# A two-layer hybrid block on one core: the next head's first transpose and its key product take other places in the order

### Which function is being tuned?

```python
def gated_delta_rule(q, k, v, g, beta, state):
    ...
    gc = jnp.cumsum(g, axis=-1)
    decay = jnp.exp(jnp.where(tril, gc[..., :, None] - gc[..., None, :], -jnp.inf))
    kb = k * beta[..., None]
    lmat = jnp.where(strict, jnp.einsum('nbhid,nbhjd->nbhij', kb, k) * decay, 0.0)
    tmat = lmat + jnp.eye(DN_CHUNK, dtype=F32)
    sol = lax.linalg.triangular_solve(tmat, rhs, left_side=True, lower=True, unit_diagonal=True)
    ...
    def step(s, xs):
        attn_n, u_n, w_n, qg_n, kd_n, gl_n = xs
        v_new = u_n - jnp.einsum('bhcd,bhde->bhce', w_n, s)
        o = jnp.einsum('bhcd,bhde->bhce', qg_n, s) + jnp.einsum('bhij,bhje->bhie', attn_n, v_new)
        s = s * gl_n + jnp.einsum('bhcd,bhce->bhde', kd_n, v_new)
        return s, o
```

### Which lines change?

In TensorE's order the first three of the six matmuls of weight eighth 6 no longer stand between `join_w6(i)` and `make_kk(n)`: `make_kk(n)` follows `join_w6(i)` at once, and all six matmuls of the eighth come behind it, ahead of `join_x6(i)`. In VectorE's order `turn_first(n, 0)` moves from behind `scan_vo(i, 2)` to behind `scan_s(i, 1)`, so that it stands ahead of `scan_r(i, 2)`, a tap of the convolution, `scan_vk(i, 2)` and `scan_vo(i, 2)`. No instruction is added or removed, and no wait.

```diff
-            def v_eighth(h, v, e, bank, k0=0, k1=2):
+            def v_eighth(h, v, e, bank):
                 s = kqv_at(h) + 4 + 2 * v + e // 4
-                if e % 4 == 0 and k0 == 0:
+                if e % 4 == 0:
                     wait_lo(pe, s)
-                products(s, 2 * (e % 4) + k0, 2 * (e % 4) + k1, bank[:, :], 0, T, e == 0 and k0 == 0, e == 7 and k1 == 2)
+                products(s, 2 * (e % 4), 2 * (e % 4) + 2, bank[:, :], 0, T, e == 0, e == 7)
...
                     turn_k(n)
                     v_eighth(n, 0, 5, PB)
                     join_w6(i)
-                    v_eighth(n, 0, 6, PB, 0, 1)
                     make_kk(n)
-                    v_eighth(n, 0, 6, PB, 1, 2)
+                    v_eighth(n, 0, 6, PB)
                     join_x6(i)
                     make_kq(n)
                     v_eighth(n, 0, 7, PB)
...
                 if more:
                     conv_v(n, 1, PA, 0, 2)
                 scan_s(i, 1)
+                if more:
+                    turn_first(n, 0)
                 scan_r(i, 2)
                 if more:
                     conv_v(n, 1, PA, 2, 3)
                 scan_vk(i, 2)
                 scan_vo(i, 2)
-                if more:
-                    turn_first(n, 0)
                 scan_s(i, 2)
                 if more:
                     conv_v(n, 1, PA, 3, 5)
```

### What did one profiled run look like?

The page is one execution under the profiler, slowest core; times in us unless marked ns, Lnnn a source line. Parts: engine busy times, 40 slices in busy tenths (PEclk is TensorE's granted clock), DMA queues, the critical chain, the costliest instruction groups (busy, mean ns, idle before and its releaser), DMA issues.

```text
span 2542.3 us, 59556 instructions
## 1 busy us (share of the span) xinstructions
PE 2414.5 (95%) x26092; PEld 1988.9 (78%) x26092; DVE 1062.6 (42%) x2211; ACT 1132.7 (45%) x2034; POOL 1186.0 (47%) x653
## 2 busy tenths in 40 slices
PE   6899999999999978899999999999999999996997
PEld 1377777777777856788888888888888888885997
DVE  1222333222240045555555554555555555553322
ACT  3423332323342235544664456544664456542443
POOL 3233333333335555466545664466545664460553
PEclk9999999999999987999999999999999999998999
DMA  9754455444444222133223332233223332325663
GB/s 398 275 187 166 179 201 208 181 183 174 176 172 157 91 83 94 60 101 109 93 86 108 101 109 77 102 101 109 93 86 109 103 108 76 102 77 206 193 190 117
DMA packets 98915, 352.15 MB, mean 139 GB/s; under 512 B 10720, under 2 KB 15200, under 8 KB 96224
## 3 DMA queue, kind: packets, MB, share of 16 engines
q1 hardware_dynamic: 98656, 348.34, 38.8%
HBM read 336.11 MB, written 12.19 MB: 137 GB/s over the span
## 4 chain that ended last, share of the span: by engine, by line
PE 66%; POOL 16%; DVE 6%; issue 4%; ACT 4%; DMA 3%; SPq 0%; POOLq 0%; DVEq 0%; ACTq 0%
PE bank L550 8%; PE bank L552 8%; PE bank L551 8%; POOL wl L401 7%; PE bank L819 5%; PE bank L713 5%; PE bank L715 4%; PE bank L714 4%; PE bank L526 3%; POOL scratch L2128 3%; POOL scratch L2148 3%; PE bank L1126 2%; PE bank L1127 2%; PE bank L1128 2%; DVE scratch L1764 2%
## 5 line engine op out<-in xcount | busy, mean ns | idle before, releaser
L401 POOL TENSOR_TENSOR wl<-raw,wh 128x1024 fp32r<-128x1024 f32 x214 | 518.9, 2435 | 662.7 <-ACT wh L396 662.7
L713 PE MATMUL bank<-hh,wh 128*128 128x512 f32 (+1 forms) x1040 | 411.7, 396 | 22.7 <-POOL hl L2118 17.8
L342 POOL TENSOR_TENSOR wl<-raw,wh 128x1024 fp32r<-128x1024 f32 x85 | 208.1, 2461 | 418.9 <-ACT wh L337 418.8
L550 PE MATMUL bank<-hh,wh 128*128 128x512 f32 x960 | 385.2, 401 | 7.4 <-DVE hl L1611 3.7
L715 PE MATMUL bank<-hh,wl 128*128 128x512 f32 (+1 forms) x1040 | 385.5, 371 | 0.0
L714 PE MATMUL bank<-hl,wh 128*128 128x512 f32 (+1 forms) x1040 | 384.5, 370 | 0.4 <-issue 0.4
L552 PE MATMUL bank<-hh,wl 128*128 128x512 f32 x960 | 375.5, 391 | 0.0
L551 PE MATMUL bank<-hl,wh 128*128 128x512 f32 x960 | 374.9, 391 | 0.0
L396 ACT ACTIVATE wh<-raw 128x1024 fp32r<-128x1024 f32 x233 | 246.2, 1058 | 267.6 <-PE bank L755 121.5
L713 PEld LDWEIGHTS bank<-hh,wh 128*128 128x128 f32 x1040 | 199.7, 192 | 61.9 <-POOL hl L2118 15.2
L550 PEld LDWEIGHTS bank<-hh,wh 128*128 128x128 f32 x960 | 180.8, 188 | 63.2 <-issue 14.7
(11 more groups left out here) (273 smaller groups left out, 4425.5 us busy)
## 6 DMA issues: line engine op xcount, KB each, us to landing
raw<-w_in SPq DMA_DIRECT2D x259, 512.0 KB, 3.5
raw<-w_ada SPq DMA_DIRECT2D x123, 512.0 KB, 6.1
raw<-w_out SPq DMA_DIRECT2D x84, 512.0 KB, 3.7
scratch<-w_ada SPq DMA_DIRECT2D x69, 512.0 KB, 6.0
scratch<-keep_g SPq DMA_DIRECT2D x16, 1024.0 KB, 6.5
scratch<-w_in SPq DMA_DIRECT2D x23, 512.0 KB, 6.9
scratch<-xT SPq DMA_DIRECT2D x2, 4096.0 KB, 12.5
keep_y<-scratch SPq DMA_DIRECT2D x30, 256.0 KB, 2.3
```

Source lines behind the costliest of these rows:

```text
L342: eng.tensor_tensor(fl[h % SPLIT], ring[ring_slot("half", h)], fh[h % SPLIT].bitcast(F32), ALU.subtract)\
L401: eng.tensor_tensor(buffers(s)[1], raw[:, s % RAW, :], buffers(s)[0].bitcast(F32), ALU.subtract)\
L550: pe.matmul(ps, w[:, k * P:(k + 1) * P], hhv[:, kk, :], start=first and k == 0, stop=False)
L713: pe.matmul(ps, w[:, k * P:(k + 1) * P], hhv[:, kk, t0:t1], start=first and k == k0, stop=False)
```

### How long did it take before?

| | |
|---|---|
| median of 3 runs | 2544.08 us (2543.77 to 2545.11) |
| the profiled execution, its time and its span | 2544.08 us, 2542.3 us |
| TensorE matmuls busy | 2414.5 us (95%) |
| VectorE busy | 1062.6 us (42%) |
| ScalarE busy | 1132.7 us (45%) |
| GpSimd busy | 1186.0 us (47%) |
| granted TensorE clock, share of full speed | 0.98 |

### What happened to the run time?

Slower: a run takes 4.1% more time than it did.

The kernel with the change took 2652.35 us in the median (2649.08 to 2656.89), against 2544.6 us for the kernel before: 1.0412 times as long, with a 95% interval of 1.0395 to 1.0431. That is 108 us slower; 59 us were forecast.

The account below looks back on a forecast made before the run. TensorE was taken as the head loop's limit: 4.26 us of new wait less 0.48 us won back, net 3.8 us a head, about 57 us for 15 heads, 59 with hand-overs, giving 2603 us, likely between 2584 and 2624.

Parts of the forecast that it names:

- A stand of 4.75 us: VectorE, at the next head's first transpose, from 1673.67 until GpSimd finishes the tile it reads at 1678.42 us.
- a new wait of 4.26 us: TensorE at the products reading the residual of scan step 2: residual ends at 1681.24, products had started at 1676.98 us.
- the key product's move is worth nothing: Key product three matmuls earlier: no gain; a possible wait for the key's square sums is swallowed by the later wait.
- the reason given: GpSimd, with the same run of work ahead of it, sets the later wait's end, so an earlier TensorE delay is swallowed.
- TensorE's 0.48 us of waiting for a split weight would be won back: TensorE's wait at 1680.82 us goes, as GpSimd gets ahead; 0.48 us a head gained.
- the transpose and mask take 1.69 us in the new place: VectorE: from the transpose's start to the mask's end, 1.69 us as in the old place (1679.35 to 1681.04).
- the upper end of its range: 2624 us for the kernel, if the mask is slowed as at times, or TensorE's waits cost it clock.
- the lower end: 2584 us for the kernel, if the mask runs quicker with GpSimd beside it.
- TensorE's matmuls behind the wait run as before: Head loop after the new wait: no term for slower matmuls in the net; lost clock only a high-end reason.
- The sum: Per head, the new TensorE wait of 4.26 us less 0.48 us won back, net 3.8 us.
- 3.8 us a head: Net loss in the head loop, for 15 heads about 57 us, put at 59 with hand-overs between engines.

### Why the prediction had the cause right and the size wrong

The change made the kernel 108 us slower (2652.35 against 2544.6 us), and the main cause is the transpose's new place. VectorE works in order, and the first transpose of the next head now stands ahead of the residual of scan step 2. It needs a tile of GpSimd that comes 4.2 us after VectorE gets there, so VectorE stands, the residual comes late, and TensorE, the limit of the loop, waits 4.38 us a head at the scan products that read it. The matmuls behind that wait then run for a while at half the clock, which costs another 2.7 us a head. With this part alone the kernel took 2653.4 us, all of the loss; with the key product's move alone it took 2545.52 us, no change.

Point by point:

- **That VectorE would stand for the tile, and TensorE behind it: right.** A stand of 4.75 us and a new wait of 4.26 us were forecast. With the whole change they are 4.2 and 4.38 us; with the transpose's move alone 4.8 and 4.9 us. That 4.26 came so near to 4.38 is partly luck, as two misses nearly cancel: the transpose and the mask took 0.85 us longer than forecast, and TensorE came to the products later because it had already waited 0.49 us at the key product, which the forecast of 4.26 us did not take off.
- **That the key product's move is worth nothing: right, and beside the transpose's move for the reason given.** It makes TensorE wait 0.49 us a head for the key's square sums. Beside the transpose's move that is swallowed by the later wait at the scan products, whose end GpSimd sets: with the transpose's move alone, the later wait was 8.7 us longer in sum. GpSimd's run of work up to the awaited tile took 27.4 us before and after, in both with one pause of 0.17 us. With the key product's move alone, it takes the place of TensorE's wait for a split weight (7.1 us in sum before), and the time stays.
- **That TensorE's 0.48 us of waiting for a split weight would be won back: right.** It is gone from TensorE's waits with the whole change, and with either part alone.
- **That the transpose and mask take 1.69 us in the new place: too low.** They take 2.5 us, 2.06 of them the mask. The forecast had a slowed mask only as a reason for the upper end of its range, and for the lower end a mask that runs quicker with GpSimd beside it; it runs slower there. The mask meets a weight split of GpSimd, which starts in the moment in which the awaited tile is done, and the mask ends about 0.2 us behind the estimated end of that split. In its old place the mask began 1.4 us into a split, met a shorter rest of it and took 1.22 us, and there too it ended about 0.2 us behind the split's estimated end. With the split held back until the mask was done, the mask took 0.43 us, TensorE's wait fell to 2.7 us a head, and the kernel took 2616.14 us. The Trainium skill, in "SBUF — State Buffer", section "SBUF: two separate sides", calls the port pair that the two engines share "an exclusive lock, not a bandwidth split", held for a whole instruction by the one that starts first, when VectorE's instruction has two inputs in SBUF and GpSimd's reads SBUF too. By that the mask, whose two inputs lie there, would have to wait for the end of the split, and the trace agrees (in one head, mask from 1556.48 to 1558.54, split from 1555.92 to about 1558.3).
- **That TensorE's matmuls behind the wait run as before: wrong, and this is the step that failed.** The sum took only idle time: 4.26 us less 0.48 us. A slower clock stood in the prediction only as a reason for the upper end of the range, and the sum put it at nothing. In one head read from the trace TensorE is granted 1.00 of its clock while it works without a gap, and 0.50 behind the wait for some five microseconds; the mean over a head, 1.00 before, is 0.96 in 13 of the 14 full heads and 0.98 in one. The scan products and what follows up to the end of the state products take 6.05 us, where the same matmuls took 3.35 us before. With matmuls that nothing uses put into the wait, so that TensorE stood only 0.8 us, the clock stayed at 1.00, the stretch took 3.45 us, and an undisturbed head took 86.0 us instead of 88.2 to 88.8. So about 2.7 us a head, 15 x 2.7 = about 40 us of the 108, are the price of the clock. The time with these matmuls was 2631.37 us, only 21 us below that of the change: other heads took up to 90.3 us there, some with pauses of TensorE whose cause stays open. So the 40 us rest on the stretch and on the undisturbed heads. The Trainium skill, in "TensorE: Matmul & The Clock Gate", section "Part 1: The HAM clock gate (the "warmup" mystery)", says that TensorE's gate grants either 1.2 or 2.4 GHz by how busy the engine has just been; the trace agrees, with a granted clock of 0.50 in the rows behind the wait and 1.00 ahead of it.

The sum as the runs have it, for a head: 4.38 us of waiting at the scan products, 0.49 us at the key product, 0.48 us won back at the weight product, and 2.7 us of slower clock: 7.1 us, for 15 heads 106 us of the 108 measured. The forecast had 3.8 us a head: of what it lacked, 2.7 us are the clock and 0.6 us the idle time, which is 4.4 us a head and not 3.8.

### What carries over to other kernels?

Before an instruction with a wait moves ahead in an in-order engine's program, compare the time at which its input is there with the time at which the engine would now reach it, and then look for what stands behind it: here a transpose that nobody needed soon held up a residual that TensorE needed next. A wait of TensorE can cost more than its length, since the matmuls behind it can run at half the clock: here 4.4 us of waiting cost about 7 us. Read that price from the windows of a trace, or work out the time both with it and without it, instead of keeping it for the edge of a range. The length of an instruction holds for its place: ask what the neighbour engine does at the new place. For a VectorE mask like this one, which met a split of GpSimd, count the rest of that split.

### What did the runs show of the hardware that was not expected?

- A mask of 128x256 elements on VectorE takes 0.43 us with GpSimd quiet and 2.06 us when a GpSimd split of 2.4 us begins just ahead of it; it ends about 0.2 us behind the split's estimated end.
- Behind a wait of 2.7 us TensorE's clock fell in some heads and stayed in others of one kernel, with the same instructions; two such heads took 84.9 and 87.2 us. Behind a wait of 4.4 us the 14 full heads of the kernel after show a mean clock of 0.96, one of 0.98 aside.
